# Keys and values of a transformer block computed by tokens, 512 features at a time, and turned afterwards

## The diff under test

For each panel, tokens become the weights (128x128 of `xhi` or `xlo`) and four tiles side by side, 512 features, are what moves. Panels are regrouped in fours: a load takes a quarter of each of four panels, so a quarter in the slot is read with a stride. The two token halves accumulate in two PSUM banks over four panels. ScalarE copies them to `by_tokens`, and TensorE turns them with 8 transposes for each group of four, into the banks that VectorE reads as before. The places of the other work in the quarter loop are moved: in particular the unit keys (`unit_key`), of which three were inside the loop, and the scaling of `v2` and `v3` now come after it, and the value shift of `v2` comes behind `prep_a`.

```diff
+GROUP = 4
-UNIT_AT = (46, 61, 62)
+PAIR_AT = {19: "k0", 21: "k1", 39: "k2", 42: "k3", 55: "v0", 58: "v1"}
+KEY_SQUARES_AT = (23, 26, 44, 47)
...
+        slot_wide = lambda m: slot(SPLIT[m]).rearrange("p (n k f) -> p k n f", n=GROUP, k=QUARTERS)
+        as_tiles = lambda ap: ap.rearrange("p (n f) -> p n f", n=GROUP)
...
+                if i in SPLIT:
+                    g, j = divmod(SPLIT.index(i), GROUP)
+                    four = a["panels"][SPLIT[GROUP * g]:SPLIT[GROUP * g] + GROUP]
+                    src = four[:, :, j * QW:(j + 1) * QW].rearrange("n p w -> p n w")
+                    sp.dma_start(split(slot(i), GROUP), src).then_inc(panel_full[SLOT[i]], 16)
+                    continue
...
-                        mm(dst, w_hi, xhi[:, k, :], start=k == 0, stop=False)
-                        mm(dst, w_hi, xlo[:, k, :], start=False, stop=False)
-                        last = mm(dst, w_lo, xhi[:, k, :], start=False, stop=k == KD - 1)
+            def four_tiles(g, j, b):
+                m = GROUP * g + j
+                at.n += 1
+                for t in range(QUARTERS):
+                    k = QUARTERS * j + t
...
+                    for n in range(2):
+                        x_hi, x_lo = (x[:, k, n * P:(n + 1) * P] for x in (xhi, xlo))
+                        mm(b[n][:, :], x_hi, whi[:, t, :], start=k == 0, stop=False)
+                        mm(b[n][:, :], x_lo, whi[:, t, :], start=False, stop=False)
+                        last = mm(b[n][:, :], x_hi, wlo[:, t, :], start=False, stop=k == KD - 1)
+                    last.then_inc(s["panel_used"] if t == QUARTERS - 1 else s["quarter_used"], 1)
+
+            def turn_tiles(g):
+                for j in range(2):
+                    b = use(f"{'kkvv'[g]}{g % 2 * 2 + j}")
+                    for n in range(2):
+                        pe.wait_ge(s["kv_raw_out"], 2 * g + n + 1)
+                        for i in range(2):
+                            last = tr(b[:, i * S + n * P:i * S + (n + 1) * P], by_tokens[:, n, (2 * j + i) * P:(2 * j + i + 1) * P],
+                                      ident)
+                    last.then_inc(s["kv_turned"], 1)
...
             for j in range(4):
                 project(lambda i: b[:, j * P:(j + 1) * P], late)
+                if j == 0:
+                    turn_tiles(3)
...
+            def kv_raw(g, n):
+                if g:
+                    act.wait_ge(s["kv_turned"], 2 * g)
+                act.wait_ge(s["panel_used"], SPLIT[GROUP * g + GROUP - 1] + 1)
+                copy(by_tokens[:, n, :], bank(f"kv_raw{g}_{n}")[:, :]).then_inc(s["kv_raw_out"], 1)
...
-                if q in UNIT_AT:
-                    unit_key(UNIT_AT.index(q))
-            for p in range(len(UNIT_AT), PAIRS):
+                if 23 <= q < 31:
+                    rate_sum(q - 23)
...
+                if q in (60, 61, 62, 63):
+                    rate_weight(2 * (q - 60))
+            two_pairs(vT, 2, "v2")
+            two_pairs(vT, 3, "v3")
+            for p in range(PAIRS):
                 unit_key(p)
...
             v_.scalar_tensor_tensor(A4, A4, -1.0, A1, MUL, MUL).then_inc(s["prep_a"], 1)
-            shifted_values(3)
+            shifted_values(2)
...
             v_.tensor_tensor(k_, k_, A2, MUL).then_inc(s["prep_k"], 1)
+            shifted_values(3)
```

More of the change, by code:

```diff
@@ L113 @@
 FILLS |= {"mak3": 1, "u1": 3, "yT": 6}
-USES = (["lora", "k0", "k1"] + [f"lora2_{p}" for p in range(PAIRS)] + ["k2", "k3", "v0", "v1", "v2", "v3", "akv"]
+USES = (["lora", "kv_raw0_0", "kv_raw0_1"] + [f"lora2_{p}" for p in range(PAIRS)]
+        + ["k0", "k1", "kv_raw1_0", "kv_raw1_1", "kv_raw2_0", "kv_raw2_1", "k2", "k3", "v0", "v1", "kv_raw3_0", "kv_raw3_1",
+           "akv", "v2", "v3"]
         + narrow_uses("aq") + ["xg", "r0", "r1", "g2"] + narrow_uses("gates") + narrow_uses("att_o") + narrow_uses("rwkv_o")
@@ L228 @@
 xs_shift xs_exp xs_prob xp_out xo_out h3_ready h3_sq h3_sum h3_ms h3_root hn3_ready ffn_silu hid_ready final stored
-w_hi w_lo w_lo_pool quarter_used xhi_ready xlo_ready dve_step act_step""".split()
+w_hi w_lo w_lo_pool quarter_used kv_raw_out kv_turned xhi_ready xlo_ready dve_step act_step""".split()
 def block_kernel(nc, a, out):
@@ L382, in _ @@
                 pool.wait_ge(s["w_hi"], q + 1)
-                pool.tensor_tensor(wlo[:, t, :], slot(SPLIT[m])[:, t * QW:(t + 1) * QW], whi[:, t, :].bitcast(F), SUB)\
+                pool.tensor_tensor(as_tiles(wlo[:, t, :]), slot_wide(m)[:, t, :, :], as_tiles(whi[:, t, :].bitcast(F)), SUB)\
                     .then_inc(s["w_lo_pool"], 1)
@@ L507, in _ @@
             project(lambda i: b[:, S:2 * S], every)
-            split_panel = Taken()
-            def two_pairs(name):
-                b = use(name)
-                for j in range(2):
[L515 to L527, removed]
-                        mm(dst, w_hi, xhi[:, k, :], start=k == 0, stop=False)
-                        mm(dst, w_hi, xlo[:, k, :], start=False, stop=False)
-                        last = mm(dst, w_lo, xhi[:, k, :], start=False, stop=k == KD - 1)
[L531 to L536, removed]
@@ L538, in _ @@
-            two_pairs("k0")
-            two_pairs("k1")
+            def four_tiles(g, j, b):
[3 more added lines that the diff above has]
+                    k = QUARTERS * j + t
+                    if t < QUARTERS - 1:
+                        pe.wait_ge(s["w_lo"], (QUARTERS - 1) * m + t + 1)
+                    else:
+                        pe.wait_ge(s["w_lo_pool"], m + 1)
+                    if g == 0:
+                        pe.wait_ge(s["xlo_ready"], k + 1)
+                    for n in range(2):
[4 more added lines that the diff above has]
+                    last.then_inc(s["panel_used"] if t == QUARTERS - 1 else s["quarter_used"], 1)
@@ L540, in _ @@
+            raws = lambda g: (use(f"kv_raw{g}_0"), use(f"kv_raw{g}_1"))
+            b = raws(0)
+            four_tiles(0, 0, b)
+            pe.wait_ge(s["const_in"], 16)
+            pe.wait_ge(s["x_sum"], 3)
+            feature_sum("x_ss", ones, lambda j: x_squares[:, j, :], 4, S)
+            for j in range(1, GROUP):
+                four_tiles(0, j, b)
             w = take()
@@ L546, in _ @@
                     .then_inc(s["panel_used"] if p == PAIRS - 1 else s["lora2_done"], 1)
-            two_pairs("k2")
-            two_pairs("k3")
-            two_pairs("v0")
+            turn_tiles(0)
+            b = raws(1)
+            for j in range(GROUP):
+                four_tiles(1, j, b)
+            b = raws(2)
+            four_tiles(2, 0, b)
+            turn_tiles(1)
+            for j in range(1, GROUP):
+                four_tiles(2, j, b)
+            b = raws(3)
+            four_tiles(3, 0, b)
+            turn_tiles(2)
             for j in range(4):
@@ L553, in _ @@
                 mm(bk[:, :], ones_bd, k_squares[:, 2 * j:2 * j + 2, :], start=True, stop=True).then_inc(s["work_done"], 1)
-            for n in ("v1", "v2", "v3"):
-                two_pairs(n)
+            for j in range(1, GROUP):
+                four_tiles(3, j, b)
             pe.wait_ge(s["hn_ready"], KD)
@@ L914, in hi_part @@
                     act.wait_ge(s["quarter_used"], (QUARTERS - 1) * (m - 1) + t + 1)
-                go(whi[:, t, :], slot(SPLIT[m])[:, t * QW:(t + 1) * QW], ACT.Copy).then_inc(s["w_hi"], 1)
+                go(as_tiles(whi[:, t, :]), slot_wide(m)[:, t, :, :], ACT.Copy).then_inc(s["w_hi"], 1)
+            def kv_raw(g, n):
[3 more added lines that the diff above has]
+                copy(by_tokens[:, n, :], bank(f"kv_raw{g}_{n}")[:, :]).then_inc(s["kv_raw_out"], 1)
+                act.wait_ge(s["kv_raw_out"], 2 * g + n + 1)
+                act.sem_inc(bank_read(f"kv_raw{g}_{n}"), 1)
             def rates():
@@ L940, in decay_before @@
             def decay_before():
-                act.wait_ge(s["lex_ready"], 1)
+                act.wait_ge(s["lex_ready"], 4)
                 go(A1, A1, ACT.Exp, scale=-DECAY)
@@ L959, in _ @@
                     go(lw[:, 0, 1:S + 1], lw[:, 0, 1:S + 1], ACT.Tanh).then_inc(s["lor_act"], 1)
-                if q == 18:
-                    rates()
-                if q in (14, 22, 30, 37):
-                    key_squares((q - 14 + 1) // 8)
-                if q == 44:
+                if q in (18, 34, 50):
+                    kv_raw(q // 16 - 1, 0)
+                if q in (19, 35, 51):
+                    kv_raw(q // 16 - 1, 1)
+                if q == 19:
+                    rates()
+                if q in KEY_SQUARES_AT:
+                    key_squares(KEY_SQUARES_AT.index(q))
+                if q == 38:
+                    decay_before()
+                if q == 41:
+                    decay_inverse()
+                if q == 57:
                     key_roots()
[L966 to L969, removed]
+            kv_raw(3, 0)
+            kv_raw(3, 1)
             events = Taken()
@@ L1015, in _ @@
             act.sem_inc(bank_read("akv"), 1)
```

(39 more changed lines are left out.)

## The computation

```python
hn = rms_norm(h, norm_mix[l])
proj = hn @ w_in[l]
q, k, v, p_rwkv, gates = jnp.split(proj, [...])
...
xs = p_rwkv + mu * (token_shift(p_rwkv) - p_rwkv)
r, k, v, xw, xa, xg = jnp.split(xs, [i1, i2, i3, i4, i5], axis=-1)
w = -jax.nn.softplus(-(w0 + jnp.tanh(xw) @ w2)) - 0.5
a = jax.nn.sigmoid(a0 + xa @ a2)
kk = (k * k_k).reshape(B, S, H, N)
kk = kk / jnp.maximum(jnp.sqrt(jnp.sum(kk * kk, axis=-1, keepdims=True)), 1e-12)
k = k * (1.0 + (a - 1.0) * k_a)
y = wkv7_scan(rh, decay, kh, vh, -kk, kk * ah)
```

## Baseline

| | |
|---|---|
| time, median of 3 (lowest, highest) | 852.58 us (851.99, 852.73) |
| the profiled execution: its time, its span on the slowest core | 859.6 us, 857.5 us |
| granted clock of the cores in it | 0.987 to 0.996 |
| key and value products, first and last start | 27.5 and 144.6 us |
| idle time of TensorE before the first product of a tile in that stretch | 7.9 us |
| the four attention key and value projections after them: start, length | 145.13 us, 14.29 us |
| share of the DMA engines, 80 to 120 us, and 160 to 200 us | 0.44, 0.99 |
| TensorE, VectorE, ScalarE, GpSimd busy over the span | 85%, 30%, 19%, 6% |
| HBM over the span | 290 GB/s |

### One profiled run, no edit

How to read it: one execution, slowest core, us unless ns; L and a number is a source line. 1 busy time by engine, 2 the same in 40 slices (tenths; PEclk the granted TensorE clock), 3 DMA queues, 4 the chain that set the end, 5 groups by cost and what they waited for, 6 DMA issues and landing times.

```text
span 857.5 us, 15120 instructions; the slowest of 8 cores (851.5 to 857.5 us)
## 1 busy us (share of the span) xinstructions
PE 727.0 (85%) x6814; PEld 449.2 (52%) x6814; DVE 255.1 (30%) x364; ACT 166.3 (19%) x271; POOL 49.3 (6%) x46
## 2 busy tenths in 40 slices
PE   4998989999999999999999999976667666666666
PEld 3888989689965655654455695422222122122111
DVE  3759678974323231113810441100000000000000
ACT  4373472021321211111200112200000000000000
POOL 0435412000000000000000000000000000000000
PEclk9999999999999999999999999999999999999998
DMA  8944636996587977999999999999999999999995
GB/s 276 332 161 141 196 114 198 289 337 208 196 237 224 324 264 269 316 339 340 335 331 335 337 340 333 332 335 337 338 335 343 341 332 334 340 340 331 331 340 184
DMA packets 34928, 250.07 MB, mean 292 GB/s; under 512 B 3952, under 2 KB 4080, under 8 KB 5040
## 3 DMA queue, kind: packets, MB, share of 16 engines
q1 hardware_dynamic: 34272, 246.14, 86.2%
q0 software_dynamic: 448, 2.88, 1.0%
q10 hardware_dynamic: 144, 0.08, 0.0%
HBM read 248.83 MB, written 0.26 MB: 290 GB/s over the span
## 4 chain that ended last, share of the span: by engine, by line
PE 51%; DMA 40%; DVE 5%; ACT 1%; issue 1%; POOL 0%; SPq 0%; DVEq 0%; ACTq 0%
DMA ring<-in_panels 17%; PE st L467 16%; DMA MTT<-in_panels 8%; DMA vecs<-in_panels 8%; PE mb L496 7%; PE st L439 5%; PE st L570 4%; DMA ring<-in_out_panels 4%; DMA vT<-in_out_panels 4%; PE st L805 3%; PE st L528 2%; PE st L530 2%; PE st L529 2%; PE st L450 1%; DVE wlo L1216 1%
## 5 line engine op out<-in xcount | busy, mean ns | idle before, releaser
L467 PE MATMUL st<-ring,vecs 128*64 128x512 f32 x320 | 78.1, 612 | 30.4 <-DMA ring<-in_panels 29.8
L528 PE MATMUL st<-xhi,whi 128*128 128x256 f32 x256 | 75.7, 296 | 7.9 <-DVE wlo L1216 5.7
L1541 DVE TENSOR_TENSOR chain<-st,vecs 128x256 f32<-128x256 f32 x11 | 4.7, 425 | 244.7 <-ACT vecs L1162 244.7
L529 PE MATMUL st<-xlo,whi 128*128 128x256 f32 x256 | 73.8, 288 | 0.0
L530 PE MATMUL st<-xhi,wlo 128*128 128x256 f32 x256 | 73.8, 288 | 0.0
L467 PE MATMUL st<-ring,hn 128*64 128x512 f32 x272 | 66.6, 605 | 1.1 <-DVE MTT L1348 1.1
L439 PE MATMUL st<-hn,ring 128*128 128x256 f32 (+1 forms) x288 | 52.8, 345 | 11.6 <-DMA ring<-in_panels 11.6
L467 PEld LDWEIGHTS st<-ring,vecs 128*64 128x64 f32 x320 | 21.2, 139 | 76.8 <-issue 40.5
L876 ACT ACTIVATE by_tokens<-st,rs 128x512 f32<-128x512 f32 x23 | 15.8, 687 | 210.5 <-PE st L467 210.5
L439 PEld LDWEIGHTS st<-hn,ring 128*128 128x128 f32 x288 | 46.1, 197 | 18.8 <-DMA ring<-in_panels 12.5
L528 PEld LDWEIGHTS st<-xhi,whi 128*128 128x128 f32 x256 | 50.4, 197 | 9.9 <-DVE wlo L1216 6.4
(11 more groups left out here) (328 smaller groups left out, 955.2 us busy)
## 6 DMA issues: line engine op xcount, KB each, us to landing
ring<-in_panels SPq DMA_DIRECT2D x131, 1024.0 KB, 16.3
vecs<-in_panels SPq DMA_DIRECT2D x26, 1024.0 KB, 31.8
MTT<-in_panels SPq DMA_DIRECT2D x15, 1024.0 KB, 32.2
kT<-in_panels SPq DMA_DIRECT2D x11, 1024.0 KB, 31.7
vT<-in_panels SPq DMA_DIRECT2D x11, 1024.0 KB, 28.3
hn<-in_panels SPq DMA_DIRECT2D x10, 1024.0 KB, 33.2
ring<-in_out_panels SPq DMA_DIRECT2D x8, 1024.0 KB, 34.3
gates<-in_panels SPq DMA_DIRECT2D x6, 1024.0 KB, 34.8
```

Of the source, the lines that this page charges most:

```text
L467: last = mm(b[halves[k % 2], :], tokens(k), w[:, k % KW * NC:(k % KW + 1) * NC], start=k < 2, stop=k >= kd - 2)
L528: mm(dst, w_hi, xhi[:, k, :], start=k == 0, stop=False)
L529: mm(dst, w_hi, xlo[:, k, :], start=False, stop=False)
```

## Measured

Run time went up by 0.65%.

The changed kernel took 1.0065 of the time of the kernel before (95% interval 1.0035 to 1.0096). On 851.9 us that is 5.5 us more, where 1 us less was forecast. In three of its six executions some cores ran at a lower clock for long stretches, and executions of that kind are left out of this ratio and of all that follow; the other three took 855.57, 856.36 and 860.60 us.

The account below looks back on a forecast made before the run. TensorE was taken to bound the keys and values: the stretch ends 9 us earlier, 8 us are given back behind it on VectorE's late chain, so 1 us less, 851.5 us, between 845 and 858 (0.40 faster, 0.25 within 0.2%, 0.35 slower).

Parts of the forecast that it names:

- the products' stretch gets 9 us shorter: Keys and values on TensorE: 384 products of 512 columns save 8 us, fewer waits 3 to 4, transposes cost 3.
- A product of 512 columns: Keys and values on TensorE: estimated at 0.22 us each, 84 us in all, against 92 us for 768 of 256 columns.
- Waits for the split parts: Keys and values: VectorE work spread more evenly over the quarters saves 3 to 4 of about 8 us of waits.
- The transposes in the stretch: Keys and values on TensorE: the 24 added transposes cost 3 us, from eight taking 1.02 us.
- VectorE's chain gives time back: Behind the products: `prep_a` done about 33 us after their end, not 20.7; merge of `ma0` at about 45, not 31.8.
- `ma2` would wait for that merge and cost 8 us: Behind the products: `ma2` needs the merge's bank, starts about 47 us after their end, not 38.5; TensorE loses some 8 us.
- the sum: Whole kernel: 9 us earlier at the stretch's end, 8 given back behind it, 1 us less, 851.5 us.
- nothing later gives it back: After `ma2`: TensorE carries the chain to about 340 us and the DMA queue behind follows its slots, so losses stay.
- the shorter DMA runs cost nothing: Panel loads: their shorter DMA runs fall where the queue has room; no cost was counted.
- The strongest way to slower, a cost per column that saves nothing: Key and value products: 0.12 us is per column, 512 columns take 0.24 us, about 859 us; no chance of its own.

## Review

### Why the prediction was wrong

The forecast was 851.5 us, 1 us less than before; the kernel came out 0.65%, 5.5 us, slower. The main cause: VectorE's work for the keys was left until after the key and value products, so that TensorE paused 4.0 us for it ahead of the small products `ma0` and then ran at half clock. With three of eight unit keys moved into the 6 us in which VectorE idles, and nothing else altered, the 4.0 us pause and the clock loss went, and the changed kernel took 0.9960 of the time of before in place of 1.0061 beside it.

- **That the products' stretch gets 9 us shorter: right in its way, 6 us in size.** From the start of the first to that of the last product it lasted 117.1 us on core 3 before and 111 us on core 2 after. A product of 512 columns was forecast at 0.22 us, from f32 passes of 512 columns; it took 0.229, so 384 of them took 88 us and not 84, against 92 for the 768 before. Waits for the split parts fell by 2.7 us, from 7.9 to 5.2, where 3 to 4 us less was forecast. The transposes in the stretch took 3 us, as forecast (eight took 1.04). Not foreseen: the kernel before itself lost up to 3.4 us of clock in this stretch (granted clock 0.83 from 80 to 90 us, and 0.69 to 0.9 in parts of 115 to 125), the changed kernel nothing. So part of the 6 us is clock that came back, and luck: on core 5, which had lost none, the stretch (from the first low-part product to the last) got only 3.3 us shorter, from 114.0 to 110.7. The Trainium skill, "TensorE: Matmul & The Clock Gate", section "Back-to-back issue gap", puts the isolated spacing at N/2.4 + 2.5 ns, which is 216 ns for 512 columns and, as an estimate by that formula, 109 for 256. The traces differ, with 229 and 120 ns for these products.
- **That VectorE's chain gives time back: right.** `prep_a`, the signal of the last vector work that `ma0` needs, was forecast 33 us after the products' end and came 33.6 us after it (172.9 against 139.3); VectorE's merge of `ma0`, which frees the PSUM bank for `ma2`, was forecast at 45 us after it and began at 43.8.
- **That `ma2` would wait for that merge and cost 8 us: not in this form.** In the changed kernel no core waited there. The wait came earlier, ahead of the first filler of `ma0`, 4.0 us on every core; I had not compared `prep_a` with the moment TensorE reaches it, 29.7 us after the end. On core 0, whose clock was back by 180 us, `ma2` began 46 us after the end, near the 47 forecast, but partly by luck: the merge had ended at 183.4 us, and `ma2` began only at 184.42. On core 2 it began 49.8 us after the end, 11.3 us later in relation to the end than before, not 8.
- **The step that failed: the sum held no term for the clock.** Behind the pause the granted clock fell to 0.5, the 1.2 GHz level, on all cores, and cost 3.4 to 8.6 us of work. Part of that passed beside the merge of `ma0`, ahead of which `ma2` could not have begun at full clock either. What it delayed beyond that is an estimate from the end of the merge and the start of `ma2`: 1.0 us on core 0 (183.4 and 184.42), 4.6 us on core 2 (184.5 and 189.12). With idle products put into TensorE's pause, the one core that kept its clock waited 1.7 us for the merge, began `ma2` at 184.47 us and the transposes of the attention probabilities at 240.7, within the 237.5 to 240.9 of the kernel before. So the late chain alone would have about cancelled the gain, as forecast, and the clock made the kernel slower. In the changed kernel the five cores that lost 6.8 to 8.6 us came to those transposes 4.4 to 6.1 us later than 240.7, and the slowest core sets the time. That the clock falls when TensorE has been idle is what the Trainium skill, "TensorE: Matmul & The Clock Gate", Part 1, says too.
- **That nothing later gives it back: right.** The last core reached the transposes of the attention probabilities 5.9 us later than before (246.8 against 240.9), and the time grew by 5.5 us. With the keys moved it was 3.9 us earlier and the time 3.4 us less (0.4% of 860.4). With the vector chain of the kernel before made 11.5 us longer it was 12.6 us later and the time grew by 11.5 us. The DMA queue, with a share of 1.0 from 340 us on in the kernel before, hides none of it.
- **That the shorter DMA runs cost nothing: right.** With the loads made whole again, at 34925 packets in place of 41069, the kernel took 1.0059 (1.0008 to 1.0109) of the time before, beside 1.0061 and 1.0065 without it. A cost of a few tenths of a per cent is not excluded.
- **The strongest way to slower, a cost per column that saves nothing: not what happened.** The products did save 4 us. The kernel was slower for another reason.

In sum: 5.8 us earlier and 11.3 us given back on core 2 is 5.5 us more, against a forecast of 9 and 8.

### What to carry to other kernels

When work of an in-order engine is moved behind a loop, compare two moments: when its last result is ready, and when the consumer arrives. Do this in the new schedule, since the consumer now comes earlier. If a pause of TensorE appears, count the half clock that may follow it beside the pause itself, read core by core, since the slowest core counts. Before giving up such a change, look where the late engine idles just ahead of the chain: here 6.0 us lay free beside the very work that came too late. Filling TensorE's pause with idle products only moved the stop to the next wait, and that kernel took 1.0188 of the time before.

### What the runs showed of the hardware

- The same pause leaves different cores at the lower clock for different times. After 4.0 us of pause the lower clock cost 3.4 to 3.5 us on three cores and 6.8 to 8.6 us on five, with the same program.
- A short wait can cost more than a long one. In the kernel with the pause filled, after 1.7 us of waiting, ahead of small products (64 and 65 columns), five cores stayed at 0.5 for 27 to 31 us, although TensorE was busy all the time; one core with the same wait stayed at 1.0. And a wait of 1.95 us for a panel, from 168.9 to 170.9 us, right behind products of 512 columns, cost no clock at all (the kernel with three keys first, core 1). What decides this is left open: no run here separates the length of the pause from the kind of products around it.
- Fp32r products of 128x128 by 256 columns start every 0.120 us and those by 512 columns every 0.229 us, 13 and 16 ns above the columns at 2.4 GHz (106.7 and 213.3 ns), while eight f32 passes of 512 columns take 3.43 us, 0.43 each, twice 512 columns at 2.4 GHz. So an estimate from f32 passes was too low for fp32r.
- Loads of 1 MB in runs of 2 KB or of 8 KB for a partition made no difference that shows: 1.0061 (1.0033 to 1.0089) and 1.0059 (1.0008 to 1.0109). The Trainium skill, "DMA: Bandwidth & Descriptors", section "Why small descriptors are slow (HBM only)", describes a cost for each packet; no cost of it showed here, where the queue had room in the stretch concerned (DMA share 0.6 between 40 and 160 us).
